# A two-block transformer kernel: 8 of 31 convolution taps move from TensorE to VectorE, with some work put in another order

**Profile.** One profiled execution on the slowest core, in us unless ns is written; L12 is line 12 of the kernel. 1 busy time (PEld: TensorE's weight loads), 2 busy tenths in 40 slices (PEclk: granted clock), 3 DMA queues, 4 the chain that ended last, 5 costly groups with the idle time before them and its releaser, 6 DMA issues.

```text
span 1163.9 us, 20299 instructions
## 1 busy us (share of the span) xinstructions
PE 1128.3 (97%) x8518; PEld 1081.5 (93%) x8518; DVE 857.0 (74%) x1348; ACT 628.4 (54%) x802; POOL 0.2 (0%) x4
## 2 busy tenths in 40 slices
PE   6999999999999999999999999999999998999997
PEld 5899899999999998898999999999998888999997
DVE  7896676777889878975767778898689857445544
ACT  6676366464443466673574644344578586434333
POOL 0000000000000000000000000000000000000000
PEclk9999999999999999999999999999999999999999
DMA  9645443756879555554336668796544044565520
GB/s 345 205 145 184 140 136 120 249 185 227 278 250 311 177 166 171 164 184 140 117 113 227 204 205 281 243 322 208 172 140 169 21 155 143 190 192 188 181 73 37
DMA packets 174027, 214.09 MB, mean 184 GB/s; under 512 B 3696, under 2 KB 155632, under 8 KB 173936
## 3 DMA queue, kind: packets, MB, share of 16 engines
q1 hardware_dynamic: 173248, 212.14, 55.6%
q10 hardware_dynamic: 688, 0.66, 0.2%
HBM read 211.74 MB, written 1.05 MB: 183 GB/s over the span
## 4 chain that ended last, share of the span: by engine, by line
PE 73%; DVE 17%; ACT 7%; issue 2%; DMA 1%; DVEq 0%; ACTq 0%
PE stream L540 15%; PE stream L542 15%; PE stream L541 15%; DVE w_lo L1609 7%; PE steps L540 5%; PE steps L541 5%; PE steps L542 5%; ACT w_hi L1066 3%; ACT probs L1066 2%; DVE conv_acc L2190 2%; PE stream L798 1%; PE steps L974 1%; PE steps L777 1%; DVE probs L1801 1%; PE stream L624 1%
## 5 line engine op out<-in xcount | busy, mean ns | idle before, releaser
L1609 DVE TENSOR_TENSOR w_lo<-raw,w_hi 128x2048 fp32r<-128x2048 f32 (+2 forms) x178 | 401.6, 2266 | 187.0 <-ACT w_hi L1066 186.2
L1066 ACT ACTIVATE w_hi<-raw 128x2048 fp32r<-128x2048 f32 (+2 forms) x178 | 336.2, 1892 | 298.1 <-PE stream L542 258.4
L540 PE MATMUL stream<-h_hi,w_hi 128*128 128x256 f32 x1592 | 455.4, 286 | 3.2 <-DVE w_lo L1609 2.8
L541 PE MATMUL stream<-h_lo,w_hi 128*128 128x256 f32 x1592 | 450.4, 283 | 0.0
L542 PE MATMUL stream<-h_hi,w_lo 128*128 128x256 f32 x1592 | 450.3, 283 | 0.0
L540 PEld LDWEIGHTS stream<-h_hi,w_hi 128*128 128x128 f32 x1592 | 305.3, 192 | 7.2 <-DVE w_lo L1609 4.9
L541 PEld LDWEIGHTS stream<-h_lo,w_hi 128*128 128x128 f32 x1592 | 305.4, 192 | 1.4 <-issue 1.0
L542 PEld LDWEIGHTS stream<-h_hi,w_lo 128*128 128x128 f32 x1592 | 305.3, 192 | 0.0
L540 PE MATMUL steps<-gu_hi,w_hi 128*128 128x256 f32 x352 | 100.0, 284 | 0.2 <-DVE gu_lo L1912 0.2
L541 PE MATMUL steps<-gu_lo,w_hi 128*128 128x256 f32 x352 | 99.6, 283 | 0.0
L542 PE MATMUL steps<-gu_hi,w_lo 128*128 128x256 f32 x352 | 99.6, 283 | 0.0
(11 more groups left out here) (370 smaller groups left out, 1641.9 us busy)
## 6 DMA issues: line engine op xcount, KB each, us to landing
raw<-in_w_ffn_in SPq DMA_DIRECT2D x66, 1024.0 KB, 5.5
raw<-in_w_in SPq DMA_DIRECT2D x54, 1024.0 KB, 5.3
raw<-in_w_ffn_out SPq DMA_DIRECT2D x33, 1024.0 KB, 5.1
ada_raw<-in_ada_w SPq DMA_DIRECT2D x24, 1024.0 KB, 6.4
raw<-in_w_out SPq DMA_DIRECT2D x8, 1024.0 KB, 5.1
raw<-in_w_proj_attn SPq DMA_DIRECT2D x8, 512.0 KB, 3.5
raw<-in_w_proj_hgrn SPq DMA_DIRECT2D x8, 512.0 KB, 4.5
raw<-in_w_o SPq DMA_DIRECT2D x4, 1024.0 KB, 5.2
```

What stands on the lines that cost most here:

```text
L540: pe.matmul(dst, w_h, x_h, start=start, stop=False, skip_group_check=True)
L541: pe.matmul(dst, w_h, x_l, start=False, stop=False, skip_group_check=True)
L1066: return act.activation(out_, in_, func, **kw)
L1609: tt(wl[m % SPL][:, 0:n], raw[m % RAW][:, 0:n], wh[m % SPL][:, 0:n].bitcast(F32), ALU.subtract)\
```

**Timings so far.**

- median of three runs: 1166.23 us
- the profiled execution: its own time: 1165.65 us
- span of its trace, first to last instruction: 1163.9 us
- TensorE (PE) busy: 1128.3 us, 97%
- VectorE (DVE) busy: 857.0 us, 74%
- ScalarE (ACT) busy: 628.4 us, 54%
- mean granted TensorE clock: 0.997 of full speed
- stage of the convolution's last taps and second attention: about 898 to 938 us
- output projection by w_o: 937.8 to 961.5 us
- third feed-forward: from 970.3 us

**Task.**

```python
def second_block(x, c, ...):
    mod = silu(c) @ ada_w + ada_b            # six rows: sh1, sc1, g1, sh2, sc2, g2
    h = rms_norm(x, mix_pre_g) * (1.0 + sc1) + sh1
    y = hybrid_mixer(h, ...)
    x = x + g1 * rms_norm(y, mix_post_g)
    h = rms_norm(x, ffn_pre_g) * (1.0 + sc2) + sh2
    y = swiglu_ffn(h, w_ffn_in, w_ffn_out)
    return x + g2 * rms_norm(y, ffn_post_g)

def hybrid_mixer(h, ...):
    q, k, v, f_logit, conv_val, conv_gate = split(h @ w_in)
    attn = fox_attention(q, k, v, log_sigmoid(f_logit + b_f))   # 8 heads of 64, causal
    u = conv_val * sigmoid(conv_gate)                            # 512 channels
    u = causal_depthwise_conv(u, conv_w, conv_b)                 # 31 taps a channel
    u = silu(layer_norm(u, conv_ln_g, conv_ln_b))
    return concatenate([attn, u]) @ w_o
```

**Patch.** Four edits, all in the second block.

1. TensorE sums taps 0 to 22 of chunk 3 (`CONV_PE = 23`); VectorE sums taps 23 to 30 of it, in turn with the same taps of chunk 2, starting with the bias. ScalarE makes 23 diagonals instead of 31 and no longer copies the sum; VectorE adds the PSUM bank to its part of the sum in an instruction of its own.
2. In TensorE's list the taps stand in groups of 4, 4 and 15 instead of 8, 8, 8 and 7, and the second logits of the second tile stand behind 8 taps instead of 16; the products with v stand ahead of the sum for the mean instead of behind it. In VectorE's list the second row maxima stand directly behind ya_lo, without 4 taps between.
3. ScalarE's squares of the first part of the new x stand behind the squares and the factor of the last part of the projection.
4. For the first pair of the feed-forward's input, ScalarE rounds the two chunks apart, and TensorE takes them in the order of the input chunks, waiting for each alone.

```diff
--- before.py
+++ after.py
@@ -37,6 +37,7 @@
 FF = 2816
 FS = FF // 256
 CONV_K = 31
+CONV_PE = 23
 SCALE = DH ** -0.5
 EPS = 1e-6
 NEG = -1e30
@@ -267,7 +268,7 @@
     gu_l = [at(f"gu_lo{i}", [P, 2, T], F32R, 193 + 2 * i) for i in range(2)]
     upad = at("conv_in", [P, 4, PADW], F32, 183)
     cv = at("conv_acc", [P, 4, T], F32, 188)
-    diag = [at(f"conv_diagonal{j}", [P, P], F32, (194, 155, 148, 124)[j // 8] + 0.5 * (j % 8)) for j in range(CONV_K)]
+    diag = [at(f"conv_diagonal{j}", [P, P], F32, (194, 155, 148)[j // 8] + 0.5 * (j % 8)) for j in range(CONV_PE)]
     yc_h = at("conv_out_hi", [P, 4, T], F32R, 148)
     yc_l = at("conv_out_lo", [P, 4, T], F32R, 155)
     sgate = at("conv_gate", [P, 2, T], F32, 192)
@@ -419,7 +420,8 @@
     f_gu, f_hi, f_lo = Event("gu_set", FS), Event("gu_hi_set", FS), Event("gu_lo_set", FS)
     evac["gu"] = f_gu.sem
 
-    c_diag, c_tap, c_pe = Event("diagonals_set", 4), Event("last_chunk_summed"), Event("last_chunk_set")
+    c_diag, c_tap = Event("diagonals_set", 3), Event("last_chunk_summed")
+    h_first, h_first_hi = Event("third_first_normed"), Event("third_first_hi")
     c_fold2 = Event("conv_squares_folded")
     c_rows, v_set = Event("cum_rows_set"), Event("values_set")
     c_f, c_cum, c_fold, c_ms, c_mu, c_cen, c_sq, c_var, c_rs, c_aff, c_act, c_hi, c_lo = (
@@ -790,12 +792,12 @@
             for e, c in BANKS[UOUT[2] + 3][1]:
                 pe.wait_ge(evac[e], c)
             pe.wait_ge(*evacuated(unit(2, "val1")))
-            for j in range(CONV_K):
+            for j in range(CONV_PE):
+                if j in (4, 8):
+                    yield
                 if j % 8 == 0:
-                    if j:
-                        yield
                     pe.wait_ge(*c_diag.at(0, j // 8))
-                mm = pe.matmul(conv_bank[:, 0:T], diag[j], upad[:, 3, j:j + T], start=j == 0, stop=j == CONV_K - 1)
+                mm = pe.matmul(conv_bank[:, 0:T], diag[j], upad[:, 3, j:j + T], start=j == 0, stop=j == CONV_PE - 1)
             mm.then_inc(c_tap.sem, 1)
             yield
 
@@ -838,8 +840,11 @@
             lo = wl[m % SPL].rearrange("p (k n) -> p k n", k=KC)
             for j in range(4):
                 pairs = [(n, k) for n in range(2) for k in (2 * j, 2 * j + 1)]
-                pe.wait_ge(*n_hi.at(NTH_NORM[5], j))
-                for n, k in pairs:
+                if j:
+                    pe.wait_ge(*n_hi.at(NTH_NORM[5], j))
+                for k, n in ((k, n) for k in (2 * j, 2 * j + 1) for n in range(2)):
+                    if j == 0 and n == 0:
+                        pe.wait_ge(*(n_hi.at(NTH_NORM[5], 0) if k else h_first_hi.at(0)))
                     out, ws = bank(m)[:, T * n:T * n + T], (slice(None), k, slice(P * n, P * n + P))
                     pe.matmul(out, hi[ws], hh[:, k, :], start=k == 0 and n == 0, stop=False, skip_group_check=True)
                     pe.matmul(out, lo[ws], hh[:, k, :], start=False, stop=False, skip_group_check=True)
@@ -1035,12 +1040,11 @@
         next(taps)
         next(second)
         next(taps)
-        next(taps)
+        next(second)
         next(second)
         pe.wait_ge(*c_fold.at(0))
         mm = pe.matmul(conv_bank[:, T:2 * T], ones, hn2[:, 0, :], start=True, stop=True)
         mm.then_inc(c_ms.sem, 1)
-        next(second)
         next(second)
         pe.wait_ge(*c_fold2.at(0))
         mm = pe.matmul(conv_bank[:, 0:T], ones, scr[:, 0, :], start=True, stop=True)
@@ -1188,10 +1192,9 @@
             out_squares(1, p_part.at(0, 1))
             out_factor(0)
             out_squares(2, p_part.at(0, 2))
-            x_squares(0)
             out_squares(3, (unit_done, UOUT[2] + 4))
             out_factor(1)
-            for j in range(1, 4):
+            for j in range(4):
                 x_squares(j)
             act.wait_ge(*x_ms2.at(0))
             f(rs_x, rest_x, ACT.Ln, scale=1.0 / D, bias=eps).then_inc(*lane.step())
@@ -1208,7 +1211,13 @@
                           bias=mod[:, 3, k:k + 1]).then_inc(*lane.step())
                     act.wait_ge(*lane.last)
                 else:
+                    if j == 0:
+                        act.wait_ge(*h_first.at(0))
+                        f(hh[:, 0, :], hn2[:, 0, :], ACT.Copy).then_inc(*lane.mark(h_first_hi))
                     act.wait_ge(*n_hn.at(NTH_NORM[5], j if j < 2 else 2))
+                    if j == 0:
+                        f(hh[:, 1, :], hn2[:, 1, :], ACT.Copy).then_inc(*lane.mark(n_hi))
+                        continue
                 f(hh[:, 2 * j:2 * j + 2, :], hn2[:, 2 * j:2 * j + 2, :], ACT.Copy).then_inc(*lane.mark(n_hi))
             rows_in(1)
 
@@ -1510,10 +1519,10 @@
         rstd(rs, A[0][:, 0:T], D, n_ms.at(4), n_rs)
 
         def diagonals(n):
-            for j in range(8 * n, min(8 * n + 8, CONV_K)):
+            for j in range(8 * n, min(8 * n + 8, CONV_PE)):
                 o = COLS["conv_w"][0] + CONV_K * 3 + j
                 ins = f(diag[j], ident, ACT.Copy, scale=par[:, o:o + 1])
-                ins.then_inc(*(lane.mark(c_diag) if j in (7, 15, 23, CONV_K - 1) else lane.step()))
+                ins.then_inc(*(lane.mark(c_diag) if j in (7, 15, CONV_PE - 1) else lane.step()))
 
         tick()
         normed_hi(4)
@@ -1561,12 +1570,9 @@
             f(v[:, :, UC * j:UC * j + UC], b2(here()), ACT.Copy).then_inc(*emptied())
             if j == 0:
                 next(first)
-                diagonals(3)
             split_ahead()
         next(first)
         next(second)
-        act.wait_ge(*c_tap.at(0))
-        f(cv[:, 3, :], conv_bank[:, 0:T], ACT.Identity, bias=pc("conv_b", 3)).then_inc(*lane.mark(c_pe))
         next(second)
         act.wait_ge(*gains_set.at(1))
         act.wait_ge(*c_ms.at(0))
@@ -2183,7 +2189,7 @@
                 for c in chunks:
                     o = COLS["conv_w"][0] + CONV_K * c + j
                     w, src = par[:, o:o + 1], upad[:, c, j:j + T]
-                    if j == 0:
+                    if j == (0 if c < 3 else CONV_PE):
                         ts_(cv[:, c, :], src, w, pc("conv_b", c), ALU.mult, ALU.add).then_inc(*lane.step())
                     else:
                         dve.wait_ge(lane.sem, lane.count + 1 - len(chunks))
@@ -2236,9 +2242,10 @@
         next(first)
         conv(range(18, 22), (2,))
         next(first)
-        conv(range(22, 26), (2,))
         next(second)
-        conv(range(26, CONV_K), (2,))
+        conv(range(22, CONV_PE), (2,))
+        dve.wait_ge(*lane.last)
+        conv(range(CONV_PE, CONV_K), (2, 3))
         step()
         split_ahead()
         dve.wait_ge(*lane.last)
@@ -2246,7 +2253,9 @@
         dve.wait_ge(*lane.last)
         tt(hn2[:, 0, :], hn2[:, 0, :], cv[:, 2, :], ALU.add).then_inc(*lane.step())
         dve.wait_ge(*lane.last)
-        dve.wait_ge(*c_pe.at(0))
+        dve.wait_ge(*c_tap.at(0))
+        tt(cv[:, 3, :], conv_bank[:, 0:T], cv[:, 3, :], ALU.add).then_inc(*lane.step())
+        dve.wait_ge(*lane.last)
         tt(hn2[:, 0, :], hn2[:, 0, :], cv[:, 3, :], ALU.add).then_inc(*lane.mark(c_fold))
         step()
         split_ahead()
@@ -2303,7 +2312,7 @@
             for k in (2 * j, 2 * j + 1):
                 ins = ts_(hn2[:, k, :], A[j][:, T * (k % 2):T * (k % 2) + T], gain[:, 1, k:k + 1], mod[:, 3, k:k + 1],
                           ALU.mult, ALU.add)
-                ins.then_inc(*(lane.mark(n_hn) if k % 2 else lane.step()))
+                ins.then_inc(*(lane.mark(n_hn) if k % 2 else lane.step() if j else lane.mark(h_first)))
 
         def low(j):
```

**Forecast.** TensorE, busy for 97% of the span, was taken to bound the kernel, with VectorE ending last in the changed stage. + 0.9 - 0.3 + 0 + 1.3 = + 1.9 us gave 1168.1 us against 1166.23, range 1166.1 to 1169.7.

**After the run.** The edit hardly moved the run time (+0.26%).

The changed kernel took 1168.98 us (median of 11 runs, 1168.03 to 1169.32), the kernel before on the same chips 1165.8 us: a ratio of 1.0026, with a 95% interval of 1.0019 to 1.0034. It is 3.0 us slower by the ratio and 3.2 by the medians. The profiled execution took 1168.05 us at a mean granted clock of 0.995, with a span of 1166.2 us against 1163.9; it is one of the fastest of the eleven, and six of the others, the median among them, have 0.991. Of all the executions in this document one is in another, slow state: 1668.39 us at a mean granted clock of 0.615, with the squares of x's first part put back; the ratios leave it out.

The account below looks back on a forecast made before the run.

Parts of the forecast that it names:

- What bounds the stage: Last attention and convolution stage: TensorE and VectorE nearly level before; after the change VectorE ends last, without free time before the centring.
- Parts 1 to 3: Last attention and convolution stage: VectorE's moved taps add 4.37 us, second logits start 3.46 us sooner, last fold 0.91 us later.
- Part 4: End of the output projection: ScalarE squares its last part before the squares of x, 0.3 us off (0 to 0.55).
- Part 5: Start of the third feed-forward: first input pair rounded by chunks, worth 0; up to 0.6 us if transposes run at full clock.
- The clock: TensorE's new 3.3 us gap before the output projection: clock falls to about half behind it, partly within the wait, costing 1.3 us.
- rival D: Around the output projection: clock stays down for two stretches, mostly in the work; about + 2.8 to + 3.9, 1169.4 us, chance 0.15.
- rival A: The forecast itself: VectorE ends last in the changed stage and the clock falls once; 1167.2 to 1169.0 us, chance 0.65.
- C: Last fold ready when TensorE is, so the saving reaches the end: at most 3.46 us plus the squares' gain, 1162.5 us, chance 0.07.
- B: TensorE's gap before the output projection: transposes and sums keep the clock up, so + 0.6, 1166.8 us, chance 0.13.

**Why the prediction was right, and where it was not.**

**What bounds the stage.** Shown: behind the new logits VectorE is busy without a break to the centring, four pairs fewer take 1.08 us off the stage, and later logits with the same work put the variance sum back by 3.46.

**Parts 1 to 3.** Predicted 0.91 us later at the variance sum; measured 0.86. Row maxima 5.02 us after the first tap, where 919.40 - 914.39 is 5.01. TensorE's wait ahead of the transposes of y, into which its 3.46 us saved were to go: 3.3 forecast, 3.21 measured. One count is wrong without effect: ScalarE loses eight diagonals, not seven.

**Part 4.** 0.3 forecast, 0.28 in the changed kernel and 0.27 alone, by the trace; in runs it drowns in the scatter.

**Part 5.** 0 forecast and found. What I added for the full clock, up to 0.6 us, was wrong in what it left out: the low part, which is waited for next, leaves 0.16 us of it in the trace and none in the runs.

**The clock.** This step failed in size. I took one fall of 3.3 us, partly spent in the wait, at 1.3 us. The profile has the lower level from 935.5 to 942.3, twice as long as in the earlier trace rows. It begins where the wait of 3.21 us ends, so of the waits it covers only the one of 1.01 us, and the rest lies in the work: 2.25 us lost, 0.54 of them already in the variance sum and the second transposes, which I had not counted. Filling the gap gave back 2.6 in the runs. That is rival D's mechanism (two stretches, since little work stands before 937.8), at D's lowest price. In the trace of the pair undone, with the same instructions up to the feed-forward, the fall is also twice as long, but partly spent in the wait as I had it, and costs 1.25; that execution loses 1.0 more behind it, a second cost that my sum took at nothing. Put into the sum, 0.86 - 0.28 + 2.25 gives 2.8 us where I wrote 1.9; the two profiled executions are 2.4 us apart, the medians 3.2.

**Where the number was lucky.** The change measured is 3.0 to 3.2 us where I forecast 1.9. That 1168.98 us lies so near the 1168.1 us named, and just inside the 1167.2 to 1169.0 of rival A, is owed in part to the base: I added to a median of 1166.23 us of three runs, and over eleven it is 1165.8. By its mechanism the profiled execution belongs to D. The change was slower by more than 0.2%, where I had held a difference within 0.2% for likelier. The rule of the Trainium skill ("TensorE: Matmul & The Clock Gate", section "HAM oscillation"), that bursts behind a wait pay at half rate, is what the traces show here (0.50 of the full clock from the end of the 3.21 us wait on); the 0.6 us that the counts of instructions alone give would have missed four fifths of the loss.

**The rivals.** C (the saving reaches the end) fell with the 3.21 us wait. B (no fall of the clock) fell with the 0.50 from 935.5 to 942.3.

**What to carry to other kernels.**

Work moved from a busy engine to one that is idle for 26% of the span is only worth what that engine has free at that place: here 3.5 us from earlier logits, and a wait of 0.49 us before the last fold that the added sum took up, against 4.4 us of work. Look first at what stands ahead of the waited-for result in the other engine's list: with 27 taps, moving two weight splits behind it took 1.9 us off (1166.13 to 1164.19), while with the splits moved 27 taps and 23 are only 0.8 us apart. Whether moving the splits in the kernel before, with all 31 taps on TensorE, would do as well, no run shows. And where a wait on TensorE grows, price the matmuls behind it at half clock as well: in the profiled execution the wait came with 0.86 us of delay and with 2.25 us of slow products.

**What the runs showed of the hardware that was not expected.**

Nine multiplications whose result nobody reads made the changed kernel 2.6 us faster (1168.98 to 1166.41), and nine others, ahead of the transposes of x, about 0.7 us each time (1164.4 to 1163.68, and 1165.43 to 1164.74). The granted clock also fell to 0.52 behind waits as short as 0.85 and 1.17 us, whose ends lie 5.6 us apart, in one profiled execution (27 taps, mean's sum first), and held at 1.00 behind longer ones, 1.46 and 1.17 us and just as far apart, in another (23 taps, splits back). The length of a wait alone does not tell whether the clock falls. One and the same kernel has runs 3 us apart (1164.66 to 1167.92, with mean clocks of 0.998 and 0.992), and an edit worth 0.3 us is seen in a trace and not in runs.
